# Reordering the accumulating matmuls of two recurrent chains so that each PSUM group is finished before the next begins

## The diff under test

Three places issue the same matmuls in another order. In the RWKV7 step, the product of a head's values and the product with its state are issued one after the other, head by head (the wait for the state stands where it did, ahead of the state products of heads 0 and 2). In its output, the three products of a head are issued together. In the mLSTM step, a head's numerator and denominator are finished one by one. Each piece of the bank is now begun with `start=True`. The number and the shapes of the matmuls, the operands and the semaphores are unchanged.

```diff
@@ rw_chain_pe @@
                 for h in range(4):
                     hs = slice(h * 64, (h + 1) * 64)
-                    mm(b[p, hs], NT[p, s, h], Vr[p, s, hs], start=(h == 0), stop=False, skip_group_check=True)
-                for h in range(4):
-                    hs = slice(h * 64, (h + 1) * 64)
+                    mm(b[p, hs], NT[p, s, h], Vr[p, s, hs], start=True, stop=False, skip_group_check=True)
                     if h % 2 == 0:
                         pe.wait_ge(chain_z, pe.due(chain_z))
                     ins = mm(b[p, hs], Ap[:, s, h, p], Z[:, c, h // 2], start=False, stop=True, skip_group_check=True)
...
-                for h in range(4):
-                    j, q = h // 2, slice(64 * (h % 2), 64 * (h % 2) + 64)
-                    mm(b[q, j * 64:(j + 1) * 64], Z[:, c, j], Rp[:, s, h, p], start=(j == 0), stop=False, skip_group_check=True)
-                for x, e in ((SA[p], E1), (Vr[p, s], E2)):
-                    for h in range(4):
-                        j, q, hs = h // 2, slice(64 * (h % 2), 64 * (h % 2) + 64), slice(h * 64, (h + 1) * 64)
-                        ins = mm(b[q, j * 64:(j + 1) * 64], x[:, hs], e[p, s, h], start=False, stop=(e is E2), skip_group_check=True)
+                for j in range(2):
+                    for k in range(2):
+                        h, q = 2 * j + k, slice(64 * k, 64 * k + 64)
+                        hs, o = slice(h * 64, (h + 1) * 64), b[q, j * 64:(j + 1) * 64]
+                        mm(o, Z[:, c, j], Rp[:, s, h, p], start=True, stop=False, skip_group_check=True)
+                        mm(o, SA[p, hs], E1[p, s, h], start=False, stop=False, skip_group_check=True)
+                        ins = mm(o, Vr[p, s, hs], E2[p, s, h], start=False, stop=True, skip_group_check=True)
@@ ml_chain_pe @@
-                for o in (0, P):
-                    for h, j, k, q, hs in heads():
-                        mm(b[q, o + j * 64:o + (j + 1) * 64], ones[p, 0:64] if o else mV[p, s, h, 0:64], mAT[p, h],
-                           start=(o == 0 and j == 0), stop=False, skip_group_check=True)
-                for o in (0, P):
-                    for h, j, k, q, hs in heads():
-                        z = mZ[:, c, j, 64:65].broadcast_to([P, 64]) if o else mZ[:, c, j, 0:64]
-                        ins = mm(b[q, o + j * 64:o + (j + 1) * 64], z, mQS[:, h, p], start=False, stop=True, skip_group_check=True)
+                for h, j, k, q, hs in heads():
+                    num, den = b[q, j * 64:(j + 1) * 64], b[q, P + j * 64:P + (j + 1) * 64]
+                    mm(num, mV[p, s, h, 0:64], mAT[p, h], start=True, stop=False, skip_group_check=True)
+                    mm(num, mZ[:, c, j, 0:64], mQS[:, h, p], start=False, stop=True, skip_group_check=True)
+                    mm(den, ones[p, 0:64], mAT[p, h], start=True, stop=False, skip_group_check=True)
+                    ins = mm(den, mZ[:, c, j, 64:65].broadcast_to([P, 64]), mQS[:, h, p], start=False, stop=True, skip_group_check=True)
```

## The program it belongs to

```python
# RWKV7, per token
sa = einsum('bhij,bhj->bhi', S, -kk_t)
S  = S * w_t + sa (x) (kk_t * a_t) + v_t (x) k_t
y  = einsum('bhij,bhj->bhi', S, r_t)

# mLSTM, per chunk of 64 tokens
num = sc * (C q) + a v          # a: the chunk's decayed scores
den = sc * (n . q) + sum(a)
h   = num / max(|den|, exp(-m_t))
C, n = decayed C, n + this chunk's keys and values
```

## Where the time went without the edit

| | before |
|---|---|
| median of 3 runs (range) | 3642.18 us (3636.06 to 3645.29) |
| the profiled execution | 3636.06 us, span 3634.3 us |
| mean granted TensorE clock | 0.951 |
| TensorE matmuls busy (PE) | 3352.2 us, 92% |
| weight loads busy (PEld) | 2491.7 us, 69% |
| VectorE / ScalarE / GpSimd busy | 43% / 18% / 8% |
| chain that ended last, by engine | PE 81%, DVE 9%, SPq 4%, DMA 3% |

### Its profile

One profiled execution on the slowest core, in us unless ns is written; L12 is line 12 of the kernel. 1 busy time (PEld: TensorE's weight loads), 2 busy tenths in 40 slices (PEclk: granted clock), 3 DMA queues, 4 the chain that ended last, 5 costly groups with the idle time before them and its releaser, 6 DMA issues.

```text
span 3634.3 us, 51474 instructions
## 1 busy us (share of the span) xinstructions
PE 3352.2 (92%) x20462; PEld 2491.7 (69%) x20462; DVE 1554.8 (43%) x3864; ACT 640.1 (18%) x1528; POOL 302.3 (8%) x396
## 2 busy tenths in 40 slices
PE   8999898999999999997877868988889999999998
PEld 5666565666567777665655634444578999999998
DVE  3445603223322333314634457743465555243333
ACT  1000011001011101012224426640111112111111
POOL 3111100000000000000001100000022330000000
PEclk9999999999999999997778969999999999999999
DMA  7565544333334333344335431031045776456775
GB/s 189 170 191 169 174 153 111 98 99 86 90 103 144 103 105 84 98 138 121 59 71 178 142 98 56 10 120 40 15 155 174 236 239 192 125 183 204 233 237 187
DMA packets 628072, 488.73 MB, mean 134 GB/s; under 512 B 92996, under 2 KB 587964, under 8 KB 623356
## 3 DMA queue, kind: packets, MB, share of 16 engines
q1 hardware_dynamic: 590156, 400.06, 37.3%
q0 software_dynamic: 13824, 67.12, 5.9%
q10 hardware_dynamic: 23856, 18.27, 1.6%
HBM read 419.85 MB, written 70.73 MB: 135 GB/s over the span
## 4 chain that ended last, share of the span: by engine, by line
PE 81%; DVE 9%; SPq 4%; DMA 3%; issue 3%; ACT 1%; DVEq 0%; ACTq 0%
PE psum L4470 22%; PE psum L411 18%; PE psum L421 9%; PE psum L442 7%; PE psum L451 3%; PE psum L3789 3%; PE psum L1419 1%; DVE arena L3644 1%; PE psum L3553 1%; PE psum L3563 1%; PE psum L3542 1%; PE psum L3947 1%; PE psum L4062 1%; DVE arena L3663 1%; PE psum L2727 1%
## 5 line engine op out<-in xcount | busy, mean ns | idle before, releaser
L4470 PE MATMUL psum<-arena 128*128 128x192 f32 (+1 forms) x5544 | 874.7, 319 | 23.1 <-DVE arena L4608 10.5
L4470 PEld LDWEIGHTS psum<-arena 128*128 128x128 f32 x5544 | 856.4, 191 | 41.1 <-DVE arena L4608 19.1
L411 PE MATMUL psum<-arena 128*128 128x384 f32 (+1 forms) x2112 | 681.3, 478 | 16.7 <-DMA arena<-in_rw_a 8.5
L411 PEld LDWEIGHTS psum<-arena 128*128 128x128 f32 x2112 | 397.3, 192 | 244.1 <-issue 17.8
L421 PE MATMUL psum<-arena 128*128 128x384 f32 (+1 forms) x1056 | 334.2, 473 | 0.0
L421 PEld LDWEIGHTS psum<-arena 128*128 128x128 f32 x1056 | 198.0, 191 | 113.7 <-issue 1.9
L442 PE MATMUL psum<-arena 128*128 128x384 f32 (+3 forms) x816 | 266.6, 482 | 5.5 <-DVE arena L559 5.5
L442 PEld LDWEIGHTS psum<-arena 128*128 128x128 f32 (+1 forms) x816 | 150.7, 189 | 99.5 <-issue 20.3
L4608 DVE SCALAR_TENSOR_TENSOR arena<-psum,arena 128x192 f32<-128x192 f32 (+1 forms) x336 | 113.9, 345 | 163.3 <-PE psum L4470 161.9
L3789 PE MATMUL psum<-arena 128*128 128x384 f32 (+1 forms) x384 | 126.6, 488 | 7.0 <-issue 7.0
L451 PE MATMUL psum<-arena 128*128 128x264 f32 (+3 forms) x576 | 130.7, 387 | 0.0
(11 more groups left out here) (593 smaller groups left out, 3727.7 us busy)
## 6 DMA issues: line engine op xcount, KB each, us to landing
arena<-in_ffa_up SPq DMA_DIRECT2D x132, 512.0 KB, 5.3
arena<-in_ffb_up SPq DMA_DIRECT2D x88, 512.0 KB, 4.3
arena<-in_ffa_down SPq DMA_DIRECT2D x48, 704.0 KB, 4.7
arena<-ws SPq DMA_DIRECT2D x44, 768.0 KB, 6.5
arena<-in_w_in SPq DMA_DIRECT2D x27, 1024.0 KB, 5.8
arena<-in_ffb_down SPq DMA_DIRECT2D x48, 384.0 KB, 3.6
ws<-arena SPq DMA_DIRECT2D x22, 768.0 KB, 5.7
arena<-ws SPq DMA_DIRECT2D x24, 576.0 KB, 5.1
```

The costliest lines, as they stand in the source:

```text
L411: ins = mm(b[:, 0:n], w[:, g, k], hC[:, k, 0:n], start=(k == 0), stop=(k == KD - 1))
L4470: ins = pe.eng.matmul(out, left[:, k], right[:, k], start=(first and k == 0), stop=(k == n - 1), skip_group_check=True)
```

## Measured

Slower: a run takes 2.5% more time than it did.

| | before | after |
|---|---|---|
| median (range), 4 runs each | 3641.85 us (3636.06 to 3645.29) | 3728.56 us (3724.31 to 3739.17) |
| ratio | | 1.0251, 95% interval 1.0238 to 1.0266 |
| span of the profiled execution | 3634.3 us | 3727.7 us |
| TensorE matmuls busy | 3352.2 us | 3459.8 us |
| VectorE / ScalarE busy | 1554.8 / 640.1 us | 1557.2 / 639.6 us |

By the medians the kernel became 86.7 us slower, 2.4%; the ratio of 1.0251 counts all twenty recorded executions of the changed kernel (3724.31 to 3741.02 us). The same 51474 instructions run; only TensorE's time has grown. These are the steps of the two chains after the change, in the chain of waits in order of time (start us, length us, what); they answer to the earlier trace rows.

The account below looks back on a forecast made before the run. The prediction took TensorE as the bound where the change acts; pauses at height changes add 4.9 us a step, 78 us in 16 steps, less about 6 us for idle time: 3714 us, range 3685 to 3740 us.

Parts of the forecast that it names:

- That TensorE bounds the stage: Where the change acts, TensorE is the bound: its instructions are 81% of the chain that ended last.
- The time of a single matmul between two of another height: Samples' code, a single height-64 matmul ahead of height 128: 0.26 us to the next start, against 0.15 us unmixed.
- The sum: Per chain step: RWKV7 state product +0.8, its output +1.3, mLSTM product +2.8; 4.9 us a step, 78 us in 16.
- The output's term: RWKV7 output: 4 groups of one and 4 of two, some 2.3 us in place of 0.61 and 0.4, +1.3.
- its term of 2.8 us a step: mLSTM product: 16 groups of one matmul, 4.0 us in place of 1.23 us, +2.8 a step.
- The correction for idle time: Last four steps of each chain, among the attention: TensorE's idle time may take up some; about 6 us taken off.
- The other way out: TensorE's pauses replace waits for the state or a bank, and the time stays at 3642 us; same 0.04.

## Afterwards

### Why the prediction was right, and what its sum left out

**The main cause.** The change multiplies the places at which TensorE goes from matmuls that contract over 64 partitions to matmuls that contract over 128, or back, from 3 to 29 inside one step of the two chains, and at each of them TensorE pauses. A matmul of 64 columns had 0.257 us between two of another height and 0.12 us behind one of the same height. With all products of the changed order at one height the kernel took 3652.47 us beside 3650.95 us for the kernel before: nothing was left of a loss of 86.7 us. The pauses stood at the changes of height and not where only the half of the array changed: eight matmuls of one height that alternate between the halves took 0.61 us in all. A pause of the same length stood where the height stayed and the width of the weights went from 64 to 128 columns: with all products at 128 partitions, the last matmul of a state product had 0.27 us from the start of its weight load to that of the dense matmul behind it (692.78 to 693.05), against 0.116 us between the matmuls ahead of it. The Trainium skill, "TensorEngine Tiling (Array Packing)", section "Key Properties", states that a change of the tiling mode, unlike a change of the tile, drains TensorE. The rows of these traces agree.

**That TensorE bounds the stage** was right. In the stretch with the dense matmuls it was busy 972 of 992 us before, and 71 of the 93 us by which the two profiled executions differ came to lie there. The loss reached the end because the dense matmuls behind a pause had nothing else to wait for.

**The time of a single matmul between two of another height**, read beforehand from a place in the samples' code where the heights already alternated (0.26 us from one matmul's start to the next), held in all three places: 0.257 us. The 0.15 us set against it for a matmul in an unmixed run was too high: the 0.60 us of that run of four include the change of height behind it, and among matmuls of one height on the same columns it is 0.12 us.

**The sum** was forecast as 0.8 + 1.3 + 2.8 = 4.9 us a step. The trace after has 0.84 us for the RWKV7 state product, 1.5 us for its output and 2.87 us for the mLSTM: 5.2 us, 84 us in 16 steps. The output's term was too small, because its two half-height matmuls of a head stand on the same columns and take 0.37 us together. With the mLSTM part alone in the new order the kernel lost 50 us, against 45 us by its term of 2.8 us a step and 46 us by the measured 2.87 us.

**The correction for idle time** was of the right kind and near its size. About 6 us were taken off for the last four steps, where TensorE waits for the attention; there the stage grew by 17 us, where the rows of the steps make 21.

**The step that failed** is a term that the sum does not have. In the first twelve steps the stage grew by 71 us, where the pauses make 12 x 5.2 = 63 us. The prediction had taken the granted clock to stay as it was, and it did not. The rows show it at the last two mLSTM steps among the projections. First the granted clock, in windows (the third column from the right) of the kernel before and then after:

```profile
1640.00:1650.00 10.00, 10.00 (x111) 7.59 (x110) 1.56 (x6) 0.75 (x2) 0.00 (x0) 1.00 0.44 141
```

```profile
1700.00:1710.00 10.00, 10.00 (x62) 6.77 (x61) 0.90 (x3) 0.74 (x2) 0.00 (x0) 0.91 0.41 128
1710.00:1720.00 10.00, 10.00 (x59) 7.55 (x58) 1.66 (x5) 0.38 (x1) 0.00 (x0) 0.84 0.05 15
```

Then the sixteen dense matmul instructions that follow such a step, in the chain of waits in order of time, before and after:

```profile
1644.26 3.76 PE psum L451 x16
```

```profile
1708.30 0.63 PE psum L2357 x8
1708.93 5.09 PE psum L451 x16
...
1718.51 5.42 PE psum L451 x16
```

Before, the sixteen took 3.76 us; behind the 4.1 us of alternating heights they took 5.09 and 5.42 us, and the eight small instructions of L2357, which stand between, took 0.63 us behind the first of the two steps and 0.38 us behind the second, as behind an earlier step at 857.16. The granted clock fell from its upper level (2.4 GHz) to the lower (1.2 GHz) for a part of the stretch, after TensorE had spent 4 us largely in pauses. In this trace the lower level set in during, or within 1 us behind, six of the twelve mLSTM steps of the stage. It did so at six of twelve also with neighbouring matmuls on different pieces and with the mLSTM part alone in the new order, and at none in the kernel before, with all products at one height, or with 7 changes of height in an mLSTM step in place of 15.

Summed over windows of 10 us, the clock's shortfall against full speed in the stage is 16.4 us before, 28.6 us after, 15.8 us with all at one height, and 15.3 us with the mLSTM's changes of height cut from 15 to 7 a step. The kernel with 7 changes grew in this stage by 49 us (1041 against 992), which is what its pauses alone make: 12 x (0.84 + 1.5 + 2.99 - 1.23) = 49 us. With the mLSTM part alone in the new order the stage grew by 43 us (1035), of which its pauses make 12 x 2.87 = 34 us, at a shortfall of 24.0 us; with neighbouring matmuls on different pieces by 70 us (1062), of which they make 12 x (0.84 + 1.08 + 2.87) = 57 us, at 31.0 us. So the 8 to 13 us that the pauses leave unexplained stood in the three kernels with 15 changes of height in an mLSTM step, and in those the clock was lower. This is one profile of each kernel, and no run held the clock fixed: that the clock makes these 8 to 13 us is argued from them and not shown by a run of its own.

**What it was not.** A wait of a matmul for the piece that its neighbour had just written would have explained the same slowdown. With the same heights but neighbours on different pieces, and with the number of starts as before, an mLSTM step took the same 4.10 us and the kernel 3728.02 us. The other way out, that the pauses take the place of waits that were there anyway, holds for some 4 us of the last steps; the kernel took 3728.56 us and not 3642.

### What to carry to other kernels

Where TensorE bounds the stage, matmuls that contract over 64 and over 128 partitions are to be issued in runs of one height: all pieces of a bank first with the one, then with the other, with the bank begun once, even if every piece is then finished late. In the profile the operand's form (`64*64` beside `128*64`) shows a change of height, and the distance between the starts of the weight loads on either side shows what it costs. Price a reordering by the number of such changes, times the pause in a row of the same kernel, and look at the granted clock behind the places where pauses pile up.

### What the runs showed of the hardware

Going on adding into the piece that the matmul ahead has just written cost nothing that the trace can show: 0.116 us between starts with it, at one height. Widening a product from 64 to 128 contracted partitions cost nothing either where it took away the changes of height: the kernel with all products at full height took 1.0009 times (0.9994 to 1.0024) the time of the kernel before. A change of the weights' width alone, from 64 to 128 columns, showed a pause as a change of height does: 0.27 us from start to start in place of 0.116 us. And 4.1 us of alternating heights were followed by the lower level of the granted clock at six of twelve steps, so that the dense matmuls behind them took longer as well: 5.09 us for sixteen instructions in place of 3.76 us.
